# Planning a decoder trunk's instruction order with longer row factors and tables, and a margin ahead of TensorE's small work

## The edit

Three assumed values of the plan change. An item of TensorE that is no chunk of a projection, and whose first need is no DMA, counts as ready 0.4 us later than before after a need on another engine. A `pow` is planned with 1.0 + 0.16 us a column instead of 0.4 + 0.16, and a `table` with 1.4 us instead of 0.8. The added `order=axis[0] - 0.0` is the value that stood there by default. No instruction is added or taken away; their order on the engines can change.

```diff
 def arrange(items):
-    hop = 0.15
+    hop, late = 0.15, 0.4
...
                 if not missing[after] and not after.led:
-                    at = max(b.end + (lag if lag is not None else 0.0 if b.engine == after.engine else hop)
+                    slack = late if after.engine == "PE" and after.kind != "chunk" and after.needs[0][0].engine != "DMA" else 0.0
+                    at = max(b.end + (lag if lag is not None else 0.0 if b.engine == after.engine else hop + slack)
                              for b, lag in after.needs)
...
-        take = item("take", "ACT", act_cost(wide) + (0.2 if rope == "aq" else 0), [job.last, k.get("copied")] + free, free=free,
+        take = item("take", "ACT", act_cost(wide) + (0.2 if rope == "aq" else 0), [job.last, k.get("copied")] + free, order=axis[0] - 0.0, free=free,
...
-        pw = item("pow", "POOL", 0.4 + 0.16 * w, [sm], q=q, w=w, src="D", factor=factor)
+        pw = item("pow", "POOL", 1.0 + 0.16 * w, [sm], q=q, w=w, src="D", factor=factor)
...
-            tab = item("table", "POOL", 0.8, [tables_ready, rotates[i - 2] if i >= 2 else None, (unit_chunks[-1]["load"], 3.0)],
+            tab = item("table", "POOL", 1.4, [tables_ready, rotates[i - 2] if i >= 2 else None, (unit_chunks[-1]["load"], 3.0)],
...
-        it = item("copyv", "ACT", 1.3 if factor else 0.6, [job.last, factor_at.get(factor), after], job=job, dest=dest, factor=factor, v=v, after=after,
+        it = item("copyv", "ACT", 1.3 if factor else 0.6, [job.last, factor_at.get(factor), after], order=axis[0] - 0.0, job=job, dest=dest, factor=factor, v=v, after=after,
```

## The program it belongs to

```python
for l in range(DEPTH):                                   # DEPTH = 2
    h = rms_norm(x, g_mix[l])
    parts = jnp.split(h @ w_in[l], IN_SPLITS, axis=-1)
    # A: sliding window, 8 heads of 64, 2 key heads, sinks
    qa = apply_rope(rms_norm(a_q.reshape(B, S, A_HEADS, A_HD), a_qn[l]), cos_h, sin_h)
    ...
    # B: latent attention: low-rank queries, keys and values, 8 heads
    q_up = (rms_norm(b_cq, b_qa_norm[l]) @ b_w_uq[l]).reshape(B, S, B_HEADS, B_NOPE + B_ROPE)
    kv_up = (rms_norm(b_ckv, b_kva_norm[l]) @ b_w_ukv[l]).reshape(B, S, B_HEADS, B_NOPE + B_V)
    ...
    # C: three dilated groups of 8 heads, combined by their softmax denominators
    # M: 4 heads of 128 into 256 normalised memory tokens
    ...
    y = jnp.einsum('bsnc,ncd->bsnd', o, w_branch[l])
    gates = jax.nn.sigmoid((gate_pre + b_gate[l]).astype(jnp.float32)).astype(x.dtype)
    x = x + jnp.einsum('bsnd,de->bse', gates * y, w_out[l])
    u = rms_norm(x, g_mlp[l]) @ w_up[l]
    x = x + jnp.square(jax.nn.relu(u)) @ w_down[l]
```

## Where the time went without the edit

| | |
|---|---|
| median of 3 runs | 1189.28 us (1188.64 to 1189.32) |
| profiled execution | 1189.76 us, span 1187.9 us |
| TensorE products busy | 1179.8 us (99%) |
| VectorE busy | 818.6 us (69%) |
| ScalarE busy | 694.1 us (58%) |
| GpSimd busy | 143.8 us (12%), 128 instructions |
| granted TensorE clock | 1.0 |
| chain of waits, by engine | PE 86%, issue 4%, DVE 4%, POOL 2%, DMA 2%, ACT 1% |

### One profiled run, no edit

The page is one execution under the profiler, slowest core; times in us unless marked ns, Lnnn a source line. Parts: engine busy times, 40 slices in busy tenths (PEclk is TensorE's granted clock), DMA queues, the critical chain, the costliest instruction groups (busy, mean ns, idle before and its releaser), DMA issues.

```text
span 1187.9 us, 17172 instructions
## 1 busy us (share of the span) xinstructions
PE 1179.8 (99%) x6168; PEld 978.6 (82%) x6168; DVE 818.6 (69%) x1314; ACT 694.1 (58%) x1066; POOL 143.8 (12%) x128
## 2 busy tenths in 40 slices
PE   9999999999999999999999999999999999999998
PEld 7888887888888888888888888878888888888887
DVE  6878888987666754444567788989876766444454
ACT  6667866655544465455475678656654445545453
POOL 6211422300000000000020133322000000000000
PEclk9999999999999999999999999999999999999999
DMA  8645446554576656666656554465545665656662
GB/s 278 211 133 167 141 122 194 156 161 148 160 214 204 182 166 191 184 187 191 192 152 196 144 155 125 135 188 174 160 139 164 180 198 172 190 182 186 187 180 103
DMA packets 111489, 204.67 MB, mean 172 GB/s; under 512 B 9206, under 2 KB 17968, under 8 KB 111408
## 3 DMA queue, kind: packets, MB, share of 16 engines
q1 hardware_dynamic: 106144, 194.64, 54.8%
q10 hardware_dynamic: 4720, 8.92, 2.4%
q0 software_dynamic: 544, 0.03, 0.0%
HBM read 200.41 MB, written 1.05 MB: 170 GB/s over the span
## 4 chain that ended last, share of the span: by engine, by line
PE 86%; issue 4%; DVE 4%; POOL 2%; DMA 2%; ACT 1%; ACTq 0%; POOLq 0%; DVEq 0%
PE ps_d L1480 20%; PE ps_d L1482 20%; PE ps_d L1481 20%; PE ps_b L1480 5%; PE ps_b L1481 5%; PE ps_b L1482 5%; PE ps_b L1509 4%; PE ps_b L1533 3%; PE ps_b L1567 3%; PE ps_b L1541 2%; POOL root L960 2%; DVE w_lo L1210 1%; DMA raw<-in_w_in_dram 1%; DVE tok L1314 1%; DMA raw<-in_m_w_kv_dram 1%
## 5 line engine op out<-in xcount | busy, mean ns | idle before, releaser
L1210 DVE TENSOR_TENSOR w_lo<-raw,w_hi 128x1024 fp32r<-128x1024 f32 (+3 forms) x382 | 451.0, 1186 | 287.2 <-ACT w_hi L1020 286.2
L1020 ACT ACTIVATE w_hi<-raw 128x1024 fp32r<-128x1024 f32 (+3 forms) x382 | 391.5, 1026 | 395.9 <-PE ps_d L1482 292.7
L1480 PE MATMUL ps_d<-w_hi,h_hi 128*128 128x512 f32 (+3 forms) x704 | 279.7, 397 | 1.3 <-DVE w_lo L1210 1.3
L1482 PE MATMUL ps_d<-w_hi,h_lo 128*128 128x512 f32 (+3 forms) x704 | 267.1, 379 | 0.0
L1481 PE MATMUL ps_d<-w_lo,h_hi 128*128 128x512 f32 (+3 forms) x704 | 266.7, 379 | 0.0
L1480 PE MATMUL ps_d<-w_hi,r_hi 128*128 128x512 f32 (+1 forms) x552 | 218.1, 395 | 0.0
L1482 PE MATMUL ps_d<-w_hi,r_lo 128*128 128x512 f32 (+1 forms) x552 | 214.1, 388 | 0.0
L1481 PE MATMUL ps_d<-w_lo,r_hi 128*128 128x512 f32 (+1 forms) x552 | 213.9, 388 | 0.0
L1480 PEld LDWEIGHTS ps_d<-w_hi,h_hi 128*128 128x128 f32 x704 | 132.5, 188 | 27.5 <-issue 4.7
L1482 PEld LDWEIGHTS ps_d<-w_hi,h_lo 128*128 128x128 f32 x704 | 132.2, 188 | 25.1
L1481 PEld LDWEIGHTS ps_d<-w_lo,h_hi 128*128 128x128 f32 x704 | 132.7, 188 | 20.5
(11 more groups left out here) (168 smaller groups left out, 1180.9 us busy)
## 6 DMA issues: line engine op xcount, KB each, us to landing
raw<-in_w_in_dram SPq DMA_DIRECT2D x150, 512.0 KB, 3.7
raw<-in_w_up_dram SPq DMA_DIRECT2D x64, 512.0 KB, 3.7
raw<-in_w_down_dram SPq DMA_DIRECT2D x64, 512.0 KB, 3.9
raw<-in_w_branch_dram SPq DMA_DIRECT2D x32, 512.0 KB, 3.8
raw<-in_m_w_kv_dram SPq DMA_DIRECT2D x16, 512.0 KB, 5.4
raw<-in_w_out_dram SPq DMA_DIRECT2D x16, 512.0 KB, 3.7
early<-in_b_gate_dram ACTq DMA_DIRECT2D x16, 256.0 KB, 3.9
raw<-in_w_in_dram SPq DMA_DIRECT2D x12, 256.0 KB, 3.2
```

Of the source, the lines that this page charges most:

```text
L1020: nc.scalar.activation(w_hi[:, u % RING, 0:kn, 0:cn], raw[:, u % RAW, 0:kn, 0:cn], ACT.Copy).then_inc(hi_split, 1)
L1210: nc.vector.tensor_tensor(w_lo[:, u % RING, 0:kn, 0:cn], raw[:, u % RAW, 0:kn, 0:cn], w_hi[:, u % RING, 0:kn, 0:cn].bitcast(F32), ALU.subt ...
L1480: nc.tensor.matmul(o, hi[:, a["c"], cut], wh, start=a["first"], stop=False)
L1482: last = nc.tensor.matmul(o, lo[:, a["c"], cut], wh, start=False, stop=a["last"])
```

## Expected

The prediction took TensorE to bound the kernel, busy 1179.8 of 1187.9 us. About 1 us from named waits and 2 us from hidden ones gave 1189.3 - 3 = 1186 us, between 1179 and 1191 us.

## Measured

New time over old: 0.9963, so close to no change.

The changed kernel took 1184.90 us (median of 7 runs, 1184.42 to 1186.79) against 1189.28 us for the kernel before, run beside it: 4.4 us less, a ratio of 0.9963 (95% interval 0.9953 to 0.9974). The forecast was 1186.0 us, 3.3 us less.

A forecast was written before the change was run, and what follows sets the result against it.

The forecast's parts named there:

- the feed-forward part can win nothing: Feed-forward part: TensorE runs without a gap, four periods taking 90.61 us, so a new order can give nothing.
- waits that the trace names: TensorE's listed waits: 0.8 and 0.3 us for rotated or scaled values, 1.3 us for weights; about 1 us gained.
- many hidden ones of under 0.2 us: Both attention parts: TensorE waits hidden in the records, each under 0.2 us, put at 2 us more gained.
- transposes that are met too early on TensorE: TensorE's queue: transposes after a rotation stand about one chunk (1.4 us) later; fewer are met before their input is there.
- the new price is a correction: GpSimd's row factors: 16 columns took 3.41 us where 2.96 was planned, 3.56 now.
- the margin brings part of the gain: TensorE's queue: the 0.4 us margin, together with the corrected prices, puts transposes after a rotation about one chunk later.
- The strongest way to slower: Layer joints: ready transposes also go a chunk later, losing two or three 1.4 us chunks per layer; about 1193 us, slower 0.18.

## Looking back

### Why the prediction was right in time and wrong in its account

**The outcome and its main cause.** The change makes the kernel 4.4 us faster (1189.28 to 1184.90 us, ratio 0.9963). The main cause is the longer price of the row factors: alone it takes 2.8 us off (1186.59 us). Three factors out of 32 bring 2.3 us: with the longer price for the second dilated group's queries in both layers the kernel took 1188.07 us, and with branch A's queries of layer 1 as well 1187.13 us, against 1189.40 us beside them. They remove waits of TensorE of 0.83, 0.80 and 0.98 us. By the medians the other 29 factors win some 1.6 us more, but the longer price also makes a wait at branch A's keys in layer 0 (2.17 us in its trace, 1.1 us by the medians), and the margin takes that wait away. With all factors, and the margin for those transposes alone, the kernel took 1185.65 us, and with the margin also for the transposes of the gated sum 1185.08 us, against 1189.57 us: 3.9 and 4.5 us less, the second the gain of the whole change within the runs' spread.

**Direction and size: right direction, mis-sized.** The forecast was 3.3 us less, within 1179 to 1191 us; it was 4.4 us. That TensorE bounds the kernel, that no instruction goes, and that the feed-forward part can win nothing held: its period is 22.65 us in both traces.

**What the waits are worth: the step that failed.** The prediction gave 1 us to waits that the trace names and 2 us to many hidden ones of under 0.2 us, spread over the attention parts. Both sizes were off. Three named waits of 0.8 to 1.0 us make up 2.6 us, and they stood in TensorE's list of waits in the kernel before: the 1.3 us for weights are in the main the two waits at the second dilated group's queries (0.57 us recorded of 0.83 in layer 0), and the 0.8 us for rotated values is the one at layer 1. A recorded idle time is what is left of a wait after the drawn length of the instruction ahead of it, so 0.57 us idle were 0.83 us, and 0.82 were 0.98. Of hidden waits the runs single out one kind, at the transposes of the gated sum, 0.3 us a layer; of the some 1.2 us left of the 4.4, 0.3 us is the recorded wait for scaled values, no longer listed after the change, and no run shows where the rest lies. So the step that failed is the sizing of the two terms: 2.6 us and more where 1 us was put, 0.6 us shown where 2 us was put. That their sum came near is in part luck, as the two errors point in opposite ways.

**Which engine's order matters: missed.** The prediction spoke of transposes that are met too early on TensorE. Two of the three waits were for weights, and came from VectorE's order: a split whose input was ready at 180.39 us ran at 191.08, behind a scaling for which VectorE first stood idle 0.63 us. The Trainium skill's page "PSUM — Partial Sum Buffer", section "Engine vs sequencer instructions", says that the queues of ScalarE, VectorE and GpSimd are strictly first in, first out; the trace agrees, as VectorE idled those 0.63 us ahead of the scaling with the split's input 4.1 us old by 184.48 us.

**That the new price is a correction: wrong at three of the four places that count.** The forecast took the mean of 16 columns, 3.41 us, against a plan of 2.96 us. At both scalings of the second dilated group the factor took 2.90 us (at 182.17 and 770.65), just under the old price, and at the keys of layer 0, with 4 columns, 1.01 us where the old price was 1.04. Only at branch A's queries of layer 1, where it took 3.83 us (at 619.35), is the longer price, 3.56 us, the nearer one. At the two scalings it wins as slack. The planner takes, of the items that VectorE can begin within 0.25 us of each other, the one with the lowest wanted place; by the plan's own clock the scaling came 0.19 us after the moment at which the split could begin, and was taken first. With 0.6 us more it falls out of that window and the split goes ahead.

**That the margin brings part of the gain: true only with the factors.** The margin alone took 1189.28 us against 1189.40, no gain. It moved transposes as forecast, and with it the 0.98 us at layer 1 went, but it put six transposes of probabilities right ahead of the product with values that needs them, in each layer, where TensorE then sat idle twice (0.68 and 0.67 us in layer 0); over that stretch it lost 2.1 us in layer 0 and 2.3 us in layer 1. The strongest way to slower that the prediction named, transposes that were ready and are put a chunk later, is of this kind; but it came at branch A's last heads and not at the joints of the layers, and inside the whole change it isn't there.

**What stays open.** Where the other 29 factors win their 1.6 us was not taken apart. The margin also moves many other items; their sum is too small to tell from zero (4.4 us less for the whole against 4.5 us less with the margin at the chosen transposes).

### What to carry to other kernels

In a kernel whose order is planned from assumed durations, a gain of some tenths of a per cent lies in a few places where an in-order engine meets an item whose input is late while ready work stands behind it: find them by comparing the start of the same product in two traces, and fix the item that is behind, on whichever engine. A price or margin acts on all items at once and its parts don't add up (0.1 and 2.8 us alone, 4.4 us together), so test each part alone, and both. A wait in the profile is longer than its recorded idle time where the instruction ahead is drawn longer than it takes.

### What the runs showed of the hardware that was not expected

The same power over 128x16 on GpSimd has two durations, about 2.9 and 3.8 us, and what VectorE does at its start tells which. The kernel before has both in layer 1; GpSimd and VectorE at the longer one, then at the shorter:

```profile
757.25 3.81 POOL L960 TENSOR_TENSOR root<-sums,power 128x16 f32<-128x16 f32 x1 [3.55 <-DVE sums L1288]
...
757.09 1.22 DVE L1210 TENSOR_TENSOR w_lo<-raw,w_hi 128x1024 fp32r<-128x1024 f32 x1
```

```profile
770.65 2.90 POOL L960 TENSOR_TENSOR root<-sums,power 128x16 f32<-128x16 f32 x1 [9.59 <-DVE sums L1288]
...
770.94 1.22 DVE L1210 TENSOR_TENSOR w_lo<-raw,w_hi 128x1024 fp32r<-128x1024 f32 x1
```

A weight split was under way when the first power began, with 1.06 us to go; beside the second a split began 0.29 us after the power, and cost it nothing. So it is with all 144 such powers in the eight traces. With no elementwise operation of two inputs from SBUF (a split or a scaling) under way on VectorE at the start, or one in its last 0.02 us, 66 took 2.89 to 2.90 us. With one that had 1.04 to 1.09 us to go, 76 took 3.80 to 3.85 us. With one that had 0.51 us to go, 2 took 3.27 us. The power is longer by what is left of VectorE's operation, less about 0.14 us. With the margin alone the split came 0.46 us after the start of the power that had taken 3.81 us at 757.25, and it took 2.90 us. No run was made to set this apart, but in these traces the factor's duration goes with the order of VectorE's items, and a price by columns alone can't be right for both.
